# Moving the scaling of the attention probabilities from VectorE to ScalarE in a two-layer NSA and GLA decoder step

## The chip, the cores and the metric

One core of a Trainium2 chip runs the program. The metric is the device time of one execution in microseconds; each kernel is run several times and the median counts. Names of engines: TensorE (PE in the profile; PEld is its weight load), VectorE (DVE), ScalarE (ACT), GpSimd (POOL), SyncE (SP).

## The reference

The reference is one inference step of a decoder trunk with two layers, for a prompt of 256 tokens and 8 sample rows with caches of 256 positions. Each layer runs native sparse attention (NSA: a compressed, a selected and a window branch, 8 heads of 64 in 2 groups) and gated linear attention (GLA) beside each other, merges them by gates, and follows with an MLP; each sub-layer ends in a layer norm. All is fp32. The part that the change touches is the softmax of the prompt's selected and window branches, and the gate that each branch is multiplied by:

```python
def masked_softmax(s, mask):
    s = jnp.where(mask, s.astype(jnp.float32), -jnp.inf)
    m = jnp.max(s, axis=-1, keepdims=True)
    p = jnp.exp(s - jnp.where(jnp.isfinite(m), m, 0.0))
    return p / jnp.maximum(jnp.sum(p, axis=-1, keepdims=True), 1e-30)
...
    g = jax.nn.sigmoid(nsa_g.reshape(B, T, NSA_GROUPS, NSA_HPG, 3))
    o_nsa = g[..., 0:1] * o_cmp + g[..., 1:2] * o_sel + g[..., 2:3] * o_win
```

With 256 keys every block is selected, so the selected branch is causal attention over all earlier rows.

## The kernel before

Each engine has its own instruction stream, written out by hand, with semaphores between the streams; an engine works strictly in the order written. `Steps` counts events of one kind per layer, and `Banks` hands out pairs of PSUM banks in a planned order: a bank is filled by TensorE (`ready`) and must be emptied (`done`) before the name two places later in the plan can be filled. There are four such pairs: `acc` for the projections, `tb` for transposes, `sc` for scores, `ob` for outputs of attention. `link` makes an engine wait for the completion of its own instruction, where the next one reads its result; `LINKS` holds how many such waits VectorE and ScalarE have in a layer.

In each layer the projections run first, then the work on the compressed keys and the caches, then the mixing loop `for k in range(9)`, written once in each engine's stream, and then the merging, output and MLP products. The change lies in the mixing loop. The prompt's attention is cut into 16 units in a layer: unit u is one head and one tile t = u // 8 of 128 queries, and holds both branches over 128 (t + 1) keys. Iteration k handles units 2k and 2k + 1:

- TensorE: `scores(k)` fills two `sc` banks; `prob_tr` transposes the probabilities of the two units of iteration k - 1; a gate projection (`gate_chunk`, 24 matmuls); `values(k - 1)` multiplies the transposed probabilities by the values into a bank `o{k-1}`; then pieces of the sample rows' attention and of GLA, which differ from iteration to iteration; up to k = 5 a second gate projection.
- VectorE: `unit_max` twice (mask, maximum, negated maximum into the small tile `st`); `prob_in` twice (copies transposed probabilities into `PT`); in iteration 5 `compressed_in`, in 2 and 5 `gla_factors`; `unit_prob` twice; a weight split `split_gate_lo` (L1563) for a later gate projection; the copies and products of the small pieces (`sample_probs_in` in iteration 1, `sample_rows_in` L1848 and `state` in 3, `head_norm(0)` in 6); another split.
- ScalarE: `unit_exp` twice, which writes the exponentials of both branches into `PS` and their sums into `st`; `gate_sigmoid`, three passes, the first (L1206) empties the bank of a gate projection; `pair_out(k - 1)` (L1370) empties the bank of the values into `onT`; small pieces (`sample_values` in iteration 2, `rms_squares`, `decays`; `sample_outputs` L1314 in iteration 7 empties the bank `gos` into `go_sb`); the high parts of weights `split_gate_hi` (L1215).

The order of the `ob` banks matters: `o0, o1, so, o2, o3, go00, go01, o4, o5, o6, gos, go10, go11, o7`, two banks in turn. `gla_values(0)` in iteration 4 takes `go00` and `go01`, and `go01` needs `o3` emptied by `pair_out(3)`. `gla_values(1)` in iteration 7 takes `go10` and `go11`, and `go11` needs `gos` emptied by `sample_outputs`.

`unit_prob` (L1735 to L1743) does four steps per unit: the reciprocal of both sums (L1740), its product with the gates (L1741), and the scaling of the probabilities of each branch in place in `PS` (L1742, L1743), the last of which releases `prob_tr` through `u_prob`.

Of the kernel before, what the change touches and what calls it, by code (L numbers as in the profile page):

```python
# [15 lines left out]
ALU = mybir.AluOpType  # L16
ACT = mybir.ActivationFunctionType
# [78 lines left out]


STORES = 13
LINKS = (233, 34)


def build(nc, A, O):
# [43 lines left out]
    with ExitStack() as ctx:  # L146
        def sb(name, shape, dt=F32):
            return ctx.enter_context(nc.sbuf_tensor(name, shape, dt))
# [4 lines left out]
        def sem(name):  # L153
            return ctx.enter_context(nc.semaphore(name))
# [96 lines left out]
        gates = sb("gates", [128, 3, 24])  # L251
# [8 lines left out]
        PS = sb("PS", [128, 2, 2, 256])  # L260
# [4 lines left out]
        st = sb("st", [128, 2, 8])  # L265
# [61 lines left out]
        act_link = Steps(sem("act_link"), 0)  # L327
        DVE_LINKS, ACT_LINKS = LINKS
        dve_link.per, act_link.per = DVE_LINKS, ACT_LINKS
# [26 lines left out]
        u_max = Steps(sem("u_max"), 16)  # L356
        u_exp = Steps(sem("u_exp"), 16)
        u_prob = Steps(sem("u_prob"), 16)
        s_qz = Steps(sem("s_qz"), 1)
        s_keys = Steps(sem("s_keys"), 7)  # L360
        s_max = Steps(sem("s_max"), 1)
# [789 lines left out]
        def _(act):  # L1151
            A_ = nc.scalar.activation
# [42 lines left out]
            for l in range(LAYERS):  # L1195
# [75 lines left out]
                def gate_sigmoid(i):  # L1271

                    m = mgT[:, i, :]
                    evac(f"mg{i}", m, ACT.Exp, scale=-1.0)
                    act.wait_ge(acc.done, acc.emptied(l, f"mg{i}"))
                    link(A_(m, m, ACT.Ln, bias=1.0))
                    A_(m, m, ACT.Exp, scale=-1.0).then_inc(mg_sig.sem, 1)
# [17 lines left out]
                def unit_exp(u):  # L1295
                    n = 128 * (u // 8 + 1)
                    act.wait_ge(u_max.sem, u_max.at(l, u + 1))
                    if u >= 2:
                        act.wait_ge(tb.ready, tb.filled(l, f"pt{u - 2}"))
                    b = sc.bank(f"sc{u}")  # L1300
                    A_(PS[:, u % 2, 0, 0:n], b[:, 0:n], ACT.Exp, scale=SCALE, bias=st[:, u % 2, 2:3],
                       accum_out=st[:, u % 2, 4:5]).then_inc(u_half.sem, 1)
                    A_(PS[:, u % 2, 1, 0:n], b[:, 256:256 + n], ACT.Exp, scale=SCALE, bias=st[:, u % 2, 3:4],
                       accum_out=st[:, u % 2, 5:6]).then_inc(sc.done, 1)

                def sample_values():

                    act.wait_ge(ob.ready, ob.filled(l, "so"))
                    A_(so_sb, ob.bank("so")[:, 0:256].rearrange("p (a n) -> p a n", a=2), ACT.Copy).then_inc(ob.done, 1)

                def sample_outputs():

                    act.wait_ge(ob.ready, ob.filled(l, "gos"))
                    A_(go_sb, ob.bank("gos")[:, :], ACT.Copy).then_inc(ob.done, 1)  # L1314

                def log_decays():

                    act.wait_ge(tb.done, tb.emptied(l, "la2"))
                    link(A_(lla[:, :, :], xla[:, :, :], ACT.Abs))
                    link(A_(lla[:, :, :], lla[:, :, :], ACT.Exp, scale=-1.0))  # L1320
                    A_(lla[:, :, :], lla[:, :, :], ACT.Ln, bias=1.0).then_inc(la_e.sem, 1)

                def decays(t):
                    if t == 1:
                        act.wait_ge(g_q.sem, g_q.at(l, 1))
                        act.wait_ge(tb.done, tb.emptied(l, "U01"))
                    act.wait_ge(sc.ready, sc.filled(l, f"gB{t}"))
                    B = sc.bank(f"gB{t}")[:, :].rearrange("p (h m n) -> p h m n", h=2, m=2)
                    link(A_(EB[:, 0, :, :], B[:, :, 0, :], ACT.Exp))
                    link(A_(EB[:, 1, :, :], B[:, :, 1, :], ACT.Exp))  # L1330
                    A_(EB[:, 2, :, :], B[:, :, 1, :], ACT.Exp, scale=-1.0).then_inc(sc.done, 1)

                def decays_after(t):
                    act.wait_ge(tb.done, tb.emptied(l, f"aft{t}"))
                    A_(kd, kd, ACT.Exp).then_inc(g_ea.sem, 1)

                def rms_squares(i):
                    n = 512 if i < 2 else 32
                    c0, m = TG[i]
                    if i > 0:  # L1340
                        act.wait_ge(sc.ready, sc.filled(l, f"rms{i - 1}"))
                    if i == 2:
                        act.wait_ge(tb.done, tb.emptied(l, "gost"))
                        A_(osq[:, 0:n].rearrange("p (h s) -> p h s", h=4), ogT[:, :, c0:c0 + m], ACT.Square).then_inc(r_sq.sem, 1)
                        return
                    for h2 in range(2):
                        name = f"go{i}{h2}"
                        act.wait_ge(ob.ready, ob.filled(l, name))
                        o = ob.bank(name)[:, 0:n // 2].rearrange("p (h t) -> p h t", h=2)
                        ins = A_(osq[:, 0:n].rearrange("p (h t) -> p h t", h=4)[:, h2:4:2, :], o, ACT.Square)  # L1350
                        if h2 == 0:
                            link(ins)
                        else:
                            ins.then_inc(r_sq.sem, 1)
                        A_(ogT[:, h2:4:2, c0:c0 + m], o, ACT.Copy).then_inc(ob.done, 1)
# [11 lines left out]
                def pair_out(p):  # L1367

                    act.wait_ge(ob.ready, ob.filled(l, f"o{p}"))
                    A_(onT[:, p % 4, 128 * (p // 4):128 * (p // 4) + 128], ob.bank(f"o{p}")[:, 0:128], ACT.Copy).then_inc(ob.done, 1)  # L1370

                for k in range(9):
                    if k < 8:
                        unit_exp(2 * k)
                        unit_exp(2 * k + 1)
                    if k < 8:
                        gate_sigmoid(2 * k + 2 if k < 7 else 15)
                    if 1 <= k < 8:
                        pair_out(k - 1)
                    if k == 0:  # L1380
                        log_decays()
                    elif k == 1:
                        act.wait_ge(tb.done, tb.emptied(l, "elas"))
                        A_(ela[:, :, :], ela[:, :, :], ACT.Exp, scale=1.0 / TAU).then_inc(ela_d.sem, 1)
                        decays(0)
                        decays_after(0)
                    elif k == 2:
                        sample_values()
                    elif k == 4:
                        rms_squares(0)  # L1390
                        decays(1)
                        decays_after(1)
                    elif k == 5:
                        rms_scale(0)
                    elif k == 7:
                        sample_outputs()
                        rms_squares(1)
                    elif k == 8:
                        rms_scale(1)
                        rms_squares(2)  # L1400
                        pair_out(7)
                    if 2 * k + 16 < GATES:
                        split_gate_hi(2 * k + 16)
                    if k < 6:
                        gate_sigmoid(2 * k + 3)
                    if 2 * k + 17 < GATES:
                        split_gate_hi(2 * k + 17)
# [82 lines left out]
        def _(dve):  # L1490
            V = nc.vector
# [53 lines left out]
            for l in range(LAYERS):  # L1545
                links = [0]

                def link(ins):

                    links[0] += 1  # L1550
                    ins.then_inc(dve_link.sem, 1)
                    dve.wait_ge(dve_link.sem, dve_link.at(l, links[0]))
# [136 lines left out]
                for i in range(3):  # L1689
                    b = tr_in(f"vcmp{i}")  # L1690
                    n = min(4, 9 - 4 * i)
# [43 lines left out]
                def unit_prob(u):  # L1735
                    t, c, g = u // 8, (u % 8) // 2, u % 2
                    n, h = 128 * (t + 1), 4 * g + c
                    dve.wait_ge(u_half.sem, u_half.at(l, u + 1))
                    dve.wait_ge(sc.done, sc.emptied(l, f"sc{u}"))
                    link(V.reciprocal(st[:, u % 2, 4:6], st[:, u % 2, 4:6]))  # L1740
                    link(V.tensor_tensor(st[:, u % 2, 6:8], st[:, u % 2, 4:6], gates[:, t, 3 * h + 1:3 * h + 3], ALU.mult))  # L1741
                    link(V.tensor_scalar(PS[:, u % 2, 0, 0:n], PS[:, u % 2, 0, 0:n], st[:, u % 2, 6:7], None, ALU.mult))  # L1742
                    V.tensor_scalar(PS[:, u % 2, 1, 0:n], PS[:, u % 2, 1, 0:n], st[:, u % 2, 7:8], None, ALU.mult).then_inc(u_prob.sem, 1)  # L1743

                def compressed_in(t):
                    if t == 1:
# [326 lines left out]
```

## Time and profile before

| | |
|---|---|
| time, median of 3 runs | 1055.88 us (1053.91 to 1056.93) |
| the profiled execution | 1057.43 us, its span 1055.7 us |
| mean granted clock of TensorE | 0.965 |
| mixing loop, layer 0 | about 165 to 279 us of the span |
| mixing loop, layer 1 | about 671 to 785 us of the span |

A timeline row gives the start of an instruction in us from the span's start, its length, engine, line, operation, what it writes and reads, and in brackets how long its engine had been idle before it and which instruction released it. Instructions of one engine overlap a little, so an instruction may start before the one ahead has ended. The granted clock is given as a share of TensorE's full clock of 2.4 GHz.

### The profile page before, as it was taken

What the parts mean: (1) busy time and instruction counts of PE and PEld (TensorE: products, weight loads), DVE (VectorE), ACT (ScalarE), POOL (GpSimd) and SP (SyncE); (2) the same over time, 40 slices, a digit from 0 to 9 for tenths busy, and PEclk for the clock granted to TensorE, in tenths of its full rate; (3) what the DMA queues carried; (4) which work ended last, traced back from release to release, by engine and by line L of the source; (5) the groups of instructions that cost most, each with busy time, mean ns of one, the idle gap of its engine ahead of it and who ended that gap; (6) DMA issues with size and microseconds to landing.
All of it is one profiled execution on the core that took longest, in us unless ns stands there. A gap on an engine that the chain in (4) does not pass through costs nothing.

```text
span 1055.7 us, 18713 instructions
## 1 busy us (share of the span) xinstructions
PE 948.2 (90%) x7551; PEld 873.7 (83%) x7551; DVE 672.9 (64%) x1267; ACT 498.6 (47%) x982; POOL 136.2 (13%) x204
## 2 busy tenths in 40 slices
PE   2898998989897999999979889999889799999993
PEld 1887777877797999999978777887769799999992
DVE  5457668768677776544464766866867676754434
ACT  3432335554556666443453232555456665643432
POOL 5001721000103000001230153200010300000110
PEclk9999998989998999999989999999999899999997
DMA  9485952222343565555747594322235445655521
GB/s 245 117 212 167 217 194 80 82 80 56 110 160 120 163 197 169 191 176 184 186 120 214 158 236 166 108 68 73 75 90 173 142 141 179 194 168 198 166 76 41
DMA packets 159224, 155.55 MB, mean 147 GB/s; under 512 B 21282, under 2 KB 154754, under 8 KB 159074
## 3 DMA queue, kind: packets, MB, share of 16 engines
q1 hardware_dynamic: 155634, 142.44, 46.2%
q0 software_dynamic: 3504, 11.91, 3.7%
q8 instruction: 60, 0.98, 0.4%
q14 instruction: 26, 0.21, 0.1%
HBM read 149.27 MB, written 9.24 MB: 150 GB/s over the span
## 4 chain that ended last, share of the span: by engine, by line
PE 73%; DVE 15%; ACT 4%; issue 3%; SPq 3%; DMA 2%; POOL 0%; ACTq 0%; DVEq 0%
PE acc L677 18%; PE acc L678 18%; PE acc L679 18%; PE tr L617 3%; PE sc L805 3%; PE acc L654 2%; DVE wlo L1518 1%; DVE st L1732 1%; DVE wlo L1563 1%; SPq L450 1%; DMA PS<-in_cache_win_kv 1%; PE sc L850 1%; PE acc L691 1%; DVE PT L1757 1%; PE acc L693 1%
## 5 line engine op out<-in xcount | busy, mean ns | idle before, releaser
L1518 DVE TENSOR_TENSOR wlo<-wt,whi 128x1024 fp32r<-128x1024 f32 x176 | 212.4, 1244 | 111.0 <-ACT whi L1169 109.6
L1169 ACT ACTIVATE whi<-wt 128x1024 fp32r<-128x1024 f32 x176 | 176.7, 1048 | 96.0 <-PE acc L679 72.0
L677 PE MATMUL acc<-big_parts,whi 128*128 128x264 f32 x704 | 200.7, 285 | 1.1 <-DVE wlo L1518 0.7
L678 PE MATMUL acc<-big_parts,whi 128*128 128x264 f32 x704 | 199.6, 283 | 0.0
L679 PE MATMUL acc<-big_parts,wlo 128*128 128x264 f32 x704 | 199.4, 283 | 0.0
L679 PE MATMUL acc<-x_parts,wlo 128*128 128x264 f32 x576 | 167.9, 292 | 0.0
L677 PE MATMUL acc<-h_parts,whi 128*128 128x264 f32 x480 | 136.4, 284 | 1.0 <-DVE wlo L1518 1.0
L678 PE MATMUL acc<-h_parts,whi 128*128 128x264 f32 x480 | 136.0, 283 | 0.0
L679 PE MATMUL acc<-h_parts,wlo 128*128 128x264 f32 x480 | 135.9, 283 | 0.0
L677 PEld LDWEIGHTS acc<-big_parts,whi 128*128 128x128 f32 x704 | 132.6, 188 | 2.3 <-DVE wlo L1518 1.5
L678 PEld LDWEIGHTS acc<-big_parts,whi 128*128 128x128 f32 x704 | 132.6, 188 | 0.1
L679 PEld LDWEIGHTS acc<-big_parts,wlo 128*128 128x128 f32 x704 | 132.0, 188 | 0.0
L679 PEld LDWEIGHTS acc<-x_parts,wlo 128*128 128x128 f32 x576 | 113.2, 197 | 0.0
L677 PE MATMUL acc<-x_parts,h_parts 128*128 128x264 f32 x352 | 108.0, 307 | 4.8 <-DVE wlo L1563 4.8
L678 PE MATMUL acc<-x_parts,h_parts 128*128 128x264 f32 x352 | 103.2, 293 | 0.0
L1206 ACT ACTIVATE onT<-acc 128x264 f32<-128x264 f32 x96 | 37.4, 390 | 126.9 <-PE acc L679 116.0
L677 PEld LDWEIGHTS acc<-h_parts,whi 128*128 128x128 f32 x480 | 90.4, 188 | 1.4 <-DVE wlo L1518 1.4
L678 PEld LDWEIGHTS acc<-h_parts,whi 128*128 128x128 f32 x480 | 90.5, 188 | 0.0
L679 PEld LDWEIGHTS acc<-h_parts,wlo 128*128 128x128 f32 x480 | 90.0, 187 | 0.0
L1206 ACT ACTIVATE BIG<-acc 128x264 f32<-128x264 f32 x68 | 26.2, 388 | 109.2 <-PE acc L679 99.9
L677 PEld LDWEIGHTS acc<-x_parts,h_parts 128*128 128x128 f32 x352 | 69.9, 199 | 7.3 <-DVE wlo L1563 5.7
L1563 DVE TENSOR_TENSOR wlo<-wt,h_parts 128x1024 fp32r<-128x1024 f32 x40 | 48.9, 1227 | 39.6 <-ACT h_parts L1215 39.5
(320 smaller groups left out, 1764.6 us busy)
## 6 DMA issues: line engine op xcount, KB each, us to landing
wt<-in_mlp_w SPq DMA_DIRECT2D x64, 1024.0 KB, 5.3
wt<-in_w_in SPq DMA_DIRECT2D x34, 1024.0 KB, 5.4
wt<-in_w_out SPq DMA_DIRECT2D x8, 1024.0 KB, 5.3
BIG<-in_cache_nsa_kv SPq DMA_DIRECT2D x24, 256.0 KB, 5.1
wt<-in_w_in SPq DMA_DIRECT2D x16, 256.0 KB, 4.5
wt<-in_w_nsa_up SPq DMA_DIRECT2D x16, 256.0 KB, 3.9
wt<-in_w_gla_up SPq DMA_DIRECT2D x8, 512.0 KB, 4.9
out_win_kv_sample<-in_cache_win_kv POOLq DMA_DIRECT2D x2, 2040.0 KB, 12.9
```

The costliest lines, as they stand in the source:

```text
L450: sp.dma_start(stg[s % 3][64 * pg:64 * pg + 64, :, :], src).then_inc(cache_in[s % 3].sem, 16)
L617: return nc.tensor.transpose(out, in_, cst[p0:p0 + np_, C_ID + p0:C_ID + p0 + np_])
L654: ins = mm(bank[0:m, 0:NT], w(k, n), mv(k), start=(first and k == 0), stop=(last and k == kn - 1))
L677: mm(bank[:, 0:NT], w[0](k0 + k, n), hi(k0 + k), start=(first and k == 0), stop=False)
L678: mm(bank[:, 0:NT], w[0](k0 + k, n), lo(k0 + k), start=False, stop=False)
L679: ins = mm(bank[:, 0:NT], w[1](k0 + k, n), hi(k0 + k), start=False, stop=(last and k == kn - 1))
L691: mm(o, w[0](k, n), hi(k), start=(k == 0), stop=False)
L805: mm(b[:, 0:270], wk, rows, start=(lp == 0), stop=(lp == 15))
L1169: A_(whi[hi_buf(t)][:, 4 * a:4 * a + 4, :], wt[slot_of(l, t)][:, 1024 * a:1024 * a + 1024].rearrange("p (k n) -> p k n", k=4), ACT.Copy).t ...
L1206: A_(dst, acc.bank(name)[0:m, 0:NT], func, **kw).then_inc(acc.done, 1)
L1518: V.tensor_tensor(wlo[slot_of(l, t)][:, 4 * a:4 * a + 4, :], wt[slot_of(l, t)][:, 1024 * a:1024 * a + 1024].rearrange("p (k n) -> p k n", ...
L1563: V.tensor_tensor(wlo[slot_of(l, t)][:, :, cols], wt[slot_of(l, t)][:, :].rearrange("p (k n) -> p k n", k=KD)[:, :, cols], gate_hi(e), ALU ...
```

## The change

VectorE's `unit_prob` keeps the reciprocal and the product with the gates and signals a new counter, `u_rec`. The two scalings of `PS` become a new function of ScalarE, `unit_scale`, two activations with function Copy and a per-partition scale from `st`; the last releases `prob_tr` through `u_prob` as before. In the stream of ScalarE both units' scalings stand directly behind both units' exponentials and ahead of `gate_sigmoid`. VectorE has two waits on itself fewer per unit (233 to 201 in a layer), ScalarE one more (34 to 50).

```diff
-LINKS = (233, 34)
+LINKS = (201, 50)
...
+        u_rec = Steps(sem("u_rec"), 16)
...
+                def unit_scale(u):
+                    n = 128 * (u // 8 + 1)
+                    act.wait_ge(u_rec.sem, u_rec.at(l, u + 1))
+                    link(A_(PS[:, u % 2, 0, 0:n], PS[:, u % 2, 0, 0:n], ACT.Copy, scale=st[:, u % 2, 6:7]))
+                    A_(PS[:, u % 2, 1, 0:n], PS[:, u % 2, 1, 0:n], ACT.Copy, scale=st[:, u % 2, 7:8]).then_inc(u_prob.sem, 1)
...
                     if k < 8:
                         unit_exp(2 * k)
                         unit_exp(2 * k + 1)
+                        unit_scale(2 * k)
+                        unit_scale(2 * k + 1)
                     if k < 8:
                         gate_sigmoid(2 * k + 2 if k < 7 else 15)
...
                     link(V.reciprocal(st[:, u % 2, 4:6], st[:, u % 2, 4:6]))
-                    link(V.tensor_tensor(st[:, u % 2, 6:8], st[:, u % 2, 4:6], gates[:, t, 3 * h + 1:3 * h + 3], ALU.mult))
-                    link(V.tensor_scalar(PS[:, u % 2, 0, 0:n], PS[:, u % 2, 0, 0:n], st[:, u % 2, 6:7], None, ALU.mult))
-                    V.tensor_scalar(PS[:, u % 2, 1, 0:n], PS[:, u % 2, 1, 0:n], st[:, u % 2, 7:8], None, ALU.mult).then_inc(u_prob.sem, 1)
+                    V.tensor_tensor(st[:, u % 2, 6:8], st[:, u % 2, 4:6], gates[:, t, 3 * h + 1:3 * h + 3], ALU.mult).then_inc(u_rec.sem, 1)
```

## Rows read from the trace of the kernel before

**Rows 1.** The page: busy us by engine, and the chain that ended last
```profile
PE 948.2 (90%) x7551; PEld 873.7 (83%) x7551; DVE 672.9 (64%) x1267; ACT 498.6 (47%) x982; POOL 136.2 (13%) x204
...
PE 73%; DVE 15%; ACT 4%; issue 3%; SPq 3%; DMA 2%; POOL 0%; ACTq 0%; DVEq 0%
```

**Rows 2.** Table by stretch: busy us of each engine, mixing loop of layer 0
```profile
core 0: us, PE busy (x) PEld busy (x) DVE busy (x) ACT busy (x) POOL busy (x), PEclk, DMA share, GB/s
165.00:279.30 114.30, 101.64 (x939) 85.42 (x940) 84.34 (x236) 61.13 (x162) 4.02 (x6) 0.93 0.27 76
```

**Rows 3.** Timeline of VectorE in iteration 1 of layer 0
```profile
182.00 0.29 DVE L1742 TENSOR_SCALAR PS<-PS,st 128x128 f32<-128x128 f32 x1
...
182.52 0.16 DVE L1740 RECIPROCAL st<-st 128x2 f32<-128x2 f32 x1
...
183.43 1.22 DVE L1563 TENSOR_TENSOR wlo<-wt,h_parts 128x1024 fp32r<-128x1024 f32 x1
184.57 0.42 DVE L1775 COPY PTs<-tr 128x256 f32<-128x256 f32 x1
```

**Rows 4.** Groups by line and form, ScalarE: count, busy us, mean ns
```profile
L1444 ACT ACTIVATE hT<-hT,lv 128x264 f32<-128x264 f32 x32 | 15.6, 504 | 5.5 <-DVE hT L1977 5.5
...
L1335 ACT ACTIVATE BIG<-BIG 128x256 f32<-128x256 f32 x4 | 1.6, 412 | 0.1
...
L1290 ACT ACTIVATE CS<-CS 128x120 f32<-128x120 f32 x4 | 1.2, 303 | 1.5 <-DVE CS L1708 1.5
```

**Rows 5.** Timeline of TensorE in iteration 1 of layer 0
```profile
183.45 0.22 PE L617 MATMUL tr<-cst,C 64*15 64x64 f32 x1
...
185.38 0.26 PE L617 MATMUL tr<-cst,xla 8*128 8x8 f32 x2 [1.39 <-DVE PTcs L1776]
```

**Rows 6.** Timelines of TensorE and VectorE in iteration 3 of layer 0
```profile
207.84 0.44 PE L617 MATMUL tr<-cst,PTs 128*128 128x128 f32 x2
...
209.70 0.65 PE L974 MATMUL tr<-BIG 64*64 64x128 f32 x8 [0.83 <-DVE onT L1848]
...
209.12 0.52 DVE L1848 COPY onT<-tr 64x16 f32<-64x16 f32 x4
```

**Rows 7.** Timelines of VectorE, ScalarE and TensorE in iteration 4 of layer 0
```profile
222.20 0.35 DVE L1742 TENSOR_SCALAR PS<-PS,st 128x256 f32<-128x256 f32 x1
...
222.86 0.16 DVE L1740 RECIPROCAL st<-st 128x2 f32<-128x2 f32 x1
...
222.18 0.39 ACT L1206 ACTIVATE mgT<-acc 128x264 f32<-128x264 f32 x1
...
223.38 0.26 ACT L1370 ACTIVATE onT<-o 128x128 f32<-128x128 f32 x1
...
223.74 1.13 PE L984 MATMUL o<-BIG 128*128 128x128 f32 x8 [0.67 <-ACT onT L1370]
```

**Rows 8.** Timelines of the three engines in iterations 6 and 7 of layer 0
```profile
256.04 1.11 DVE L1840 SCALAR_TENSOR_TENSOR Sst<-Sst,ela,tr 128x128 f32<-128x128 f32 x4
...
262.03 0.39 ACT L1206 ACTIVATE mgT<-acc 128x264 f32<-128x264 f32 x1
...
264.96 0.60 ACT L1314 ACTIVATE BIG<-o 128x512 f32<-128x512 f32 x1 [0.75 <-PE o L1022]
...
262.43 0.43 PE L874 MATMUL o<-cv 15*64 15x128 f32 x4 [1.58 <-DVE PT L1757]
...
265.66 1.13 PE L984 MATMUL o<-BIG 128*128 128x128 f32 x8 [0.76 <-ACT BIG L1314]
```

**Rows 9.** Timeline of ScalarE in iteration 2 of layer 0
```profile
199.76 0.38 ACT L1309 ACTIVATE PTs<-o 128x256 f32<-128x256 f32 x1 [4.09 <-PE o L919]
```

**Rows 10.** Table by stretch (columns as in rows 2), and TensorE's pause in layer 1
```profile
210.80:217.40 6.60, 6.60 (x38) 6.03 (x32) 2.98 (x8) 0.00 (x0) 0.00 (x0) 0.50 0.00 0
...
233.20:235.50 2.30, 0.00 (x0) 0.00 (x0) 2.20 (x7) 1.85 (x8) 0.00 (x0) 1.00 1.01 255
235.50:239.00 3.50, 3.44 (x29) 3.21 (x30) 3.15 (x7) 0.37 (x2) 0.00 (x0) 1.00 0.28 94
...
692.00:695.40 3.40, 3.40 (x15) 3.14 (x14) 0.64 (x2) 2.51 (x5) 0.00 (x0) 0.51 0.00 0
...
691.00 0.26 PE L617 MATMUL tr<-cst,xla 8*128 8x8 f32 x2 [1.40 <-DVE PTcs L1776]
```

## The prediction

> **What bounds the kernel now.** I read the busy shares first, then the chain of work that ended last. TensorE is busy 90% of the span and carries 73% of the chain; VectorE carries 15%, ScalarE 4% [rows 1]. The whole change lies in the mixing loop `for k in range(9)`, which runs once in each of two layers. So the next view is the table of busy time over that stretch: of 114.3 us TensorE works 101.6, VectorE 84.3 and ScalarE 61.1, and the mean granted clock is 0.93 [rows 2]. Both layers look alike to 0.3 us. TensorE therefore sets the time, and the question for each part of the change is which of its few waits (12.7 us a layer) gets shorter or longer. The timelines of the three engines, iteration by iteration, answer that. I write k for the loop index; units 0 to 7 are 128 wide (k = 0 to 3), units 8 to 15 are 256 wide (k = 4 to 7).
>
> **What VectorE loses.** Per unit two scalings go. Width 128: the first scaling starts at 182.00 and the next unit's reciprocal at 182.52, so 0.52 us a unit [rows 3]. Width 256: 222.20 to 222.86, 0.66 us [rows 7]. Over 32 units that is 16 x 0.52 + 16 x 0.66 = 18.9 us of VectorE time, some 0.1 more per unit where the gate product no longer waits for itself. It counts only where TensorE waits for something that VectorE does behind `unit_prob`.
>
> **What ScalarE gains.** 64 scalings from SBUF to SBUF with a per-partition operand. No row has just this form. The nearest is line 1444, SBUF to SBUF with such an operand: 504 ns for 264 columns. Lines 1335 and 1290, without one, give 412 ns for 256 and 303 ns for 120 columns, a slope of 0.80 ns a column [rows 4]. So with the operand 504 - 136 x 0.80 = 0.395 us at width 128 and 0.498 at 256; without it 0.31 and 0.41. I take the upper pair, which is nearest in source and operand, and keep the lower as the other end. Neither end can be negative: work is added to this engine. A pair of units adds four, about 1.5 us at width 128 and 1.9 at 256 after overlap, 28.5 us busy in all.
>
> **Where they stand in the queue.** The scalings follow the pair's four exponentials, wait for `u_rec`, and stand ahead of `gate_sigmoid`, `pair_out` and all else in the iteration. Who waits for those on TensorE decides.
>
> Iteration 0: the gate's evacuation is 0.7 us late and the next ScalarE work waits for VectorE anyway. Nothing. Iteration 2: VectorE does `gla_factors` before `unit_prob`, so ScalarE stands still for some 1.8 us; behind that its next needed copy waits 4.09 us for TensorE [rows 9], which covers it. Iteration 5 has the same stall behind `compressed_in` and `gla_factors`; the late work is an evacuation whose bank is needed an iteration later. Nothing, unless that cover shrinks below the 1.8 us.
>
> Iteration 1, a gain. TensorE stood idle 1.39 us until VectorE had copied PTcs; that copy follows `unit_prob`, a 1.2 us weight split (183.43) and the PTs copy (184.57) [rows 3, 5]. VectorE arrives 1.1 us sooner, but the transposes that PTs needs end only at 183.45 + 0.22 = 183.67 [rows 5]. So PTs starts at about 183.72 rather than 184.57: 0.85 us gained.
>
> Iteration 3, a gain. TensorE waits 0.83 us for onT L1848, which follows `unit_prob` and a split; what it reads is ready at 207.84 + 0.44 = 208.28, and it started at 209.12 [rows 6]. It can start about 208.35: 0.75 us gained, 0.08 of the wait left.
>
> Iteration 4, a loss. `gla_values(0)` needs the bank that `pair_out(3)` empties; TensorE already waits 0.67 us for it (onT L1370, 223.38) [rows 7]. VectorE's reciprocals are ready by 222.2 and 222.7, so the four wide scalings run back to back from 222.21 and end near 224.18; the gate's evacuation moves from 222.18 to about 224.09, and everything behind it by 1.9 us (1.57 with the short scaling). The pause becomes 2.6 us.
>
> Iterations 6 and 7, a small loss. VectorE leaves `unit_prob` 1.5 us sooner in iteration 6, but the sample states wait for TensorE (the state update started at 256.04 and can start at 255.63), so `unit_max(14)` and the probabilities that TensorE waits 1.58 us for come only 0.4 us sooner. In iteration 7 ScalarE's evacuation moves from 262.03 to 264.05, the copy go_sb L1314 from 264.96 to about 265.44 (with 0.42 + 0.46 + 0.33 + 0.19 of gate and `pair_out` work between), and TensorE, which waits for that copy, starts `gla_values(1)` at 266.14 instead of 265.66 [rows 8]: 0.5 us lost net (0.1 with the short scaling).
>
> Sum per layer: -0.85 - 0.75 + 1.9 + 0.5 = +0.8 us, or +0.1 with the short scaling. Two layers: +1.6 (0.2 to 1.6). The profiled execution took 1057.4 us against a median of 1055.9, so I add the sum to the median: 1057.5.
>
> **The clock, which the sum leaves out.** Behind two of the pauses that shrink the granted clock fell to 0.50, the lower level of 1.2 GHz: 6.6 us after iteration 3's in layer 0, and 3.4 us after iteration 1's in layer 1, where the pause is 1.40 us [rows 10]. There is a third of 3.5 us, after iteration 3's in layer 1. TensorE was busy throughout them, so at 2.4 GHz each would take half: they cost 3.3, 1.7 and 1.75, 6.75 in all. But a 2.3 us pause without any matmul in iteration 5 was followed by the full clock [rows 10], in both layers. So a pause alone doesn't decide it, and iteration 4's pause of 2.6 us, between short matmuls, may or may not drop the clock. I count lost and new stretches as even.
> The Trainium skill ("TensorE: Matmul & The Clock Gate", the section on the HAM clock gate) says the clock is granted by how busy TensorE has recently been. By that rule the longer pause should be the likelier to lower it, which speaks for the slower rival below; in this trace the 2.3 us pause did not.
>
> **Rivals.** *The clock comes back:* the shorter pauses of iterations 1 and 3 end the three low stretches and iteration 4 makes no new one. 1057.5 - 6.75 = 1050.8 for all three; about 1053 for two. For it: the clock fell at three of the four such places (not after iteration 1 of layer 0), and the pauses there nearly vanish or shrink by more than half. Against it: the thin matmuls around them stay.
> *The clock falls in iteration 4 (slower):* the pause before `gla_values(0)` grows from 0.67 to 2.6 us behind narrow matmuls. If the clock falls after it as after iteration 3, that costs 1.7 to 3.3 us a layer, so 3.4 to 6.6: 1060.9 to 1064.1. It decides at one such stretch in either layer with the others kept (1059.2). For it: shorter pauses of 0.83 and 1.40 us did this. Against it: iteration 5.
> *Everything is hidden:* VectorE's gains and ScalarE's delays both fall into waits that I placed wrongly. 1055.9. For it: the sum is a difference of parts larger than itself.
> *ScalarE becomes the bound:* the 28.5 us all lie on the path, less the 3.2 gained: 1081. Against it: ScalarE is busy 61 of 114 us [rows 2] and waits for TensorE in most iterations.
> The Trainium skill ("ScalarE: Activation LUTs", the rules for kernel authors) sends multiplications to VectorE and not to ScalarE. That speaks against the change, and this last rival is what it would come to; here the rows give 0.35 us on VectorE against an estimated 0.50.
>
> **How the numbers follow.** Forecast (+1.6) 0.48; hidden 0.11; the clock comes back 0.13; the clock falls in iteration 4 0.24; ScalarE bound 0.04. The first two lie within 0.3% (3.2 us, about what a measurement can tell here): same 0.59, faster 0.13, slower 0.28. The range runs from 1052, which leaves out only the case that nearly all low stretches go, to 1062, inside the two-layer case of the falling clock; outside are about 0.1 on each side.
>
> **What would show it.** Right, if TensorE's wait for PTcs falls from 1.4 to about 0.5 us, the wait for onT L1848 from 0.83 to about 0.1, the wait for onT L1370 rises from 0.67 to about 2.5, and the wait for go_sb from 0.76 to about 1.6, in both layers, with wide scalings at 0.41 to 0.50 us. Wrong, if the wait in iteration 4 stays below 1.5 us (the scalings are cheaper or overlap more), if TensorE starts to wait for the gate's evacuations in iterations 2 or 5, or if low-clock stretches come or go in numbers; then the clock decides and not the sum.

## The result and the profile after

The changed kernel takes 1062.47 us (median of four, 1061.23 to 1063.32); the kernel before, on the same chip, 1055.51 (1053.91 to 1056.93). The ratio is 1.0065, interval 1.005 to 1.008: 7.0 us slower, 0.5 us above the top of the predicted range. In the following, a difference is between medians, and against the kernel before it is with runs of that kernel on the same chip (medians 1055.0 to 1055.7). Differences against the changed kernel go across chips. What is read from a trace comes from one execution of each kernel: the two profiled here took 1061.23 and 1057.43 us and are only 3.8 us apart.

The page of the changed kernel, busy us by engine and then the chain that ended last, answers to [rows 1]:

```profile
PE 953.1 (90%) x7551; PEld 876.7 (83%) x7551; DVE 651.7 (62%) x1203; ACT 522.8 (49%) x1046; POOL 136.7 (13%) x204
...
PE 77%; DVE 13%; ACT 5%; issue 3%; DMA 1%; SPq 1%; POOL 0%; ACTq 0%; DVEq 0%
```

The 64 scalings went from one engine to the other as intended: VectorE executes 64 instructions fewer and is busy 21 us less, ScalarE 64 more and 24 us more. TensorE does the same 7551 matmuls and is busy 4.9 us longer. It holds 77% of the chain, against 73%. This points to TensorE and not to the two engines that exchanged the work.

The table by stretch over the mixing loops, from the first matmul of `scores(0)` to the first matmul of the product that follows the loop (line 654 before, 655 after); first the kernel before, then the changed one, layer 0 and layer 1 each (columns as in [rows 2], whose stretch ends some 4 us later):

```profile
core 0: us, PE busy (x) PEld busy (x) DVE busy (x) ACT busy (x) POOL busy (x), PEclk, DMA share, GB/s
165.39:275.41 110.02, 97.75 (x930) 82.38 (x930) 80.52 (x230) 57.46 (x156) 4.02 (x6) 0.95 0.27 76
671.46:781.11 109.65, 97.37 (x930) 82.06 (x930) 80.50 (x230) 57.57 (x156) 4.02 (x6) 0.95 0.27 75
...
163.28:273.52 110.24, 97.10 (x929) 81.46 (x930) 70.95 (x198) 69.74 (x188) 4.01 (x6) 0.95 0.27 76
669.35:784.89 115.54, 102.81 (x929) 86.04 (x930) 71.08 (x198) 69.94 (x188) 4.01 (x6) 0.90 0.27 75
```

Layer 0's loop grew by 0.2 us and layer 1's by 5.9. Layer 1's has 5.4 us more busy time of TensorE for the same matmuls, at a granted clock of 0.90 instead of 0.95.

The new scalings, ScalarE's groups by line and form (count, busy us, mean ns, then idle before them and what ended it):

```profile
L1311 ACT ACTIVATE PS<-PS,st 128x256 f32<-128x256 f32 x16 | 8.1, 508 | 0.5
L1310 ACT ACTIVATE PS<-PS,st 128x256 f32<-128x256 f32 x16 | 8.0, 500 | 9.1 <-DVE st L1750 9.1
...
L1311 ACT ACTIVATE PS<-PS,st 128x128 f32<-128x128 f32 x16 | 6.4, 402 | 0.5
L1310 ACT ACTIVATE PS<-PS,st 128x128 f32<-128x128 f32 x16 | 6.3, 393 | 3.9 <-DVE st L1750 3.5
```

TensorE's waits in layer 1's loop (line that waits, what it waits for: us in total, times, longest):

```profile
PE o L985 <- ACT onT L1377: 2.6, 1, 2.6
...
PE o L985 <- ACT BIG L1321: 1.6, 1, 1.6
PE o L875 <- DVE PT L1764: 1.4, 1, 1.4
...
PE tr L618 <- DVE PTcs L1783: 0.5, 1, 0.5
```

These are the four waits that the prediction works with: before `gla_values(0)` in iteration 4 (0.67 us before, [rows 7]), before `gla_values(1)` in iteration 7 (0.76, [rows 8]), iteration 7's wait for probabilities (1.58, [rows 8]) and the wait for PTcs in iteration 1 (1.39, [rows 5]). The wait for the onT copy in iteration 3 (0.83, [rows 6]) is no longer in the list. Layer 0's list has the same longest waits in these four places.

How the pause of iteration 4 comes about, timeline of ScalarE and TensorE in layer 1 (start, us, line, tile, count, idle before and its releaser):

```profile
722.77 0.51 ACT L1311 ACTIVATE PS<-PS,st 128x256 f32<-128x256 f32 x1
...
723.18 0.49 ACT L1310 ACTIVATE PS<-PS,st 128x256 f32<-128x256 f32 x1
723.71 0.51 ACT L1311 ACTIVATE PS<-PS,st 128x256 f32<-128x256 f32 x1
724.12 0.37 ACT L1207 ACTIVATE mgT<-acc 128x264 f32<-128x264 f32 x1
724.52 0.42 ACT L1277 ACTIVATE mgT<-mgT 128x264 f32<-128x264 f32 x1
724.98 0.42 ACT L1278 ACTIVATE mgT<-mgT 128x264 f32<-128x264 f32 x1
725.30 0.26 ACT L1377 ACTIVATE onT<-o 128x128 f32<-128x128 f32 x1
725.66 1.13 PE L985 MATMUL o<-BIG 128*128 128x128 f32 x8 [2.57 <-ACT onT L1377]
...
727.78 2.07 PE L957 MATMUL sc<-cst,xla 128*128 128x256 f32 x4
```

The scalings run without a gap, then the gate's evacuation and its two steps, and only then the 0.26 us copy that empties the bank for TensorE. The last line shows something that the sum of the prediction doesn't hold: four matmuls of line 957, which start 2.1 us after the end of the pause, take 2.07 us. In iteration 1 of the same execution (start 182.15) the same four took 1.13 us. The clock has dropped, and the table by stretch says for how long. Its first two lines run from early in iteration 0 to iteration 4's pause, the next two lie behind that pause, the last in iteration 7:

```profile
core 0: us, PE busy (x) PEld busy (x) DVE busy (x) ACT busy (x) POOL busy (x), PEclk, DMA share, GB/s
167.20:217.80 50.60, 46.78 (x485) 39.74 (x483) 35.67 (x101) 38.03 (x105) 0.00 (x0) 1.00 0.29 84
675.80:726.40 50.60, 46.19 (x480) 39.27 (x480) 34.64 (x95) 36.43 (x97) 0.00 (x0) 1.00 0.29 85
...
218.10:224.90 6.80, 6.52 (x28) 5.20 (x30) 0.42 (x1) 2.71 (x10) 0.00 (x0) 0.50 0.01 2
...
726.70:736.90 10.20, 10.20 (x51) 8.72 (x51) 3.20 (x8) 3.83 (x9) 0.00 (x0) 0.50 0.01 2
774.50:781.30 6.80, 6.80 (x36) 4.30 (x35) 2.37 (x8) 1.91 (x5) 3.82 (x6) 0.50 0.26 58
```

Granted clock 0.50, the level of 1.2 GHz, for 6.8 us in layer 0 and 10.2 us in layer 1, both from about the start of `gla_values(0)` on (218.38 and 725.66). TensorE is busy in nearly all of it, so at 2.4 GHz it would take half: 3.3 and 5.1 us lost. The stretches behind iterations 1 and 3 that [rows 10] show of before are gone. The last line is a third new one: it starts 1.8 us after the start of layer 1's `gla_values(1)`, behind iteration 7's longer pause, and costs 3.4 us.

```profile
772.69 1.13 PE L985 MATMUL o<-BIG 128*128 128x128 f32 x8 [1.61 <-ACT BIG L1321]
```

### The profile page after: what moved, and what is told of

The parts are those of the page before. It is cut to its first block, busy times and chain, and to the rows that moved or that the text cites. A ratio compares the mean times of both kernels' runs of the same rounds, so it can differ in the third digit from the quotient of the medians.

```text
span 1059.5 us, 18713 instructions
## 1 busy us (share of the span) xinstructions
PE 953.1 (90%) x7551; PEld 876.7 (83%) x7551; DVE 651.7 (62%) x1203; ACT 522.8 (49%) x1046; POOL 136.7 (13%) x204
## 4 chain that ended last, share of the span: by engine, by line
PE 77%; DVE 13%; ACT 5%; issue 3%; DMA 1%; SPq 1%; POOL 0%; ACTq 0%; DVEq 0%
PE acc L678 19%; PE acc L679 18%; PE acc L680 18%; PE tr L618 3%; PE sc L806 3%; PE acc L655 3%; PE acc L692 1%; DVE wlo L1527 1%; DVE BIG L1643 1%; PE sc L851 1%; PE acc L693 1%; PE acc L694 1%; DVE st L1741 1%; PE tr L1009 1%; PE o L881 1%
## 5 line engine op out<-in xcount | busy, mean ns | idle before, releaser
L678 PE MATMUL acc<-x_parts,h_parts 128*128 128x264 f32 x352 | 105.7, 300 | 4.8 <-DVE wlo L1572 4.8
L679 PE MATMUL acc<-x_parts,h_parts 128*128 128x264 f32 x352 | 101.4, 288 | 0.0
```

The costliest lines, as they stand in the source:

```text
L678: mm(bank[:, 0:NT], w[0](k0 + k, n), hi(k0 + k), start=(first and k == 0), stop=False)
L679: mm(bank[:, 0:NT], w[0](k0 + k, n), lo(k0 + k), start=False, stop=False)
```

## Experiments

Three theories stood against each other. *Clock* (Theory 1 in the texts below): the longer pause in iteration 4 lowers TensorE's clock behind it, and costs more than its length. *Direct* (Theory 2): the change costs what its waits cost, +1.6 us, and the rest is chance from run to run. Theory 3: scalings cost time on ScalarE wherever they stand. Each of the twelve kernels makes, fills or removes one pause or several. "Direct" below is the sum of the four terms of the prediction that a kernel keeps (iteration 1: -0.85, iteration 3: -0.75, iteration 4: +1.9, iteration 7: +0.5 of a predicted, 0.85 of a measured lengthening), times two layers. For a single iteration I use the measured lengthening of the wait.

**Undo iteration 4's delay alone.** ScalarE still scales all units, but in iteration 4 behind `pair_out`:

```
-                        unit_scale(2 * k)
-                        unit_scale(2 * k + 1)
+                        if k != 4:
+                            unit_scale(2 * k)
+                            unit_scale(2 * k + 1)
 ...
                         pair_out(k - 1)
+                    if k == 4:
+                        unit_scale(2 * k)
+                        unit_scale(2 * k + 1)
```

> The changed kernel, with the four scalings of iteration 4 moved behind pair_out(3) in ScalarE's stream; all other iterations as changed. Theory 1 (the lengthened pause ahead of gla_values(0) lowers TensorE's clock, and that is most of the loss): the pause goes back to 0.7 us, no low-clock stretch follows iteration 4, and the time falls by the 1.9 us of direct delay in each of two layers and by the clock besides, some 7 to 9 us: 1053 to 1056. Theory 2 (only the direct delay counts, the clock comes and goes by itself): minus 3.8, 1058 to 1060. Theory 3 (the scalings cost on ScalarE wherever they stand): no change, 1061 to 1063.

Measured: 1051.33 us (1049.73 to 1054.51), before 1055.31, ratio 0.9962 (0.9948 to 0.9976). That is below the range that I had expected from the clock. Against the changed kernel it is 11.1 us, for a wait that is 1.9 us shorter in each layer (back at 0.7). The direct 3.8 us leave 7.3 to explain. The table by stretch shows the clock at 1.00 behind `gla_values(0)`, where it had been 0.50:

```profile
core 0: us, PE busy (x) PEld busy (x) DVE busy (x) ACT busy (x) POOL busy (x), PEclk, DMA share, GB/s
214.00:228.00 14.00, 13.32 (x116) 11.21 (x112) 8.04 (x21) 11.31 (x30) 0.00 (x0) 1.00 0.27 76
231.60:235.00 3.40, 3.40 (x17) 2.98 (x18) 2.59 (x6) 0.27 (x2) 0.00 (x0) 0.50 0.27 88
722.00:734.00 12.00, 10.41 (x90) 8.47 (x90) 6.54 (x17) 9.60 (x26) 0.00 (x0) 1.00 0.22 59
736.80:740.20 3.40, 3.40 (x18) 3.40 (x17) 3.23 (x11) 0.71 (x2) 0.00 (x0) 0.50 0.02 8
```

The two low stretches that are there lie behind iteration 5's pause, which in the profile of before had none.

**Make the pause without the change.** In the kernel before, four ScalarE copies that nobody reads stand ahead of `gate_sigmoid` in iteration 4:

```
+                    if k == 4:
+                        for i in range(4):
+                            link(A_(rr[:, 0:256], cst[:, C_ID:C_ID + 256], ACT.Copy, scale=epsc))
                     if k < 8:
                         gate_sigmoid(2 * k + 2 if k < 7 else 15)
```

> The kernel before, with four copies of 256 columns with a per-partition scale (some 2.1 us, nobody reads the result) put on ScalarE ahead of gate_sigmoid in iteration 4 only; VectorE keeps all scalings. Theory 1: the pause ahead of gla_values(0) becomes 2.7 us, a low-clock stretch follows in each layer, and the time rises by 2 x 2.1 and by the clock's 3 to 6: 1062 to 1066. Theory 2: plus 4.2, 1059 to 1060. Theory 3 (it is the scalings and not the pause): below 1058.

Measured: 1065.39 us (1062.55 to 1066.32), ratio 1.0081 (1.0051 to 1.0111): +10.1 by the medians, +8.5 by the ratio. TensorE's wait and the table by stretch behind it, layer 0 and layer 1:

```profile
PE o L984 <- ACT onT L1370: 2.8, 1, 2.8
```

```profile
227.80:231.20 3.40, 3.40 (x13) 2.27 (x12) 0.16 (x1) 2.18 (x7) 0.00 (x0) 0.50 0.02 5
733.00:743.20 10.20, 10.20 (x51) 8.52 (x50) 3.19 (x8) 3.83 (x9) 0.00 (x0) 0.50 0.01 2
```

The wait is 2.1 us longer in each layer, 4.2 direct; the execution is 8.5 to 10.1 longer. Nothing else of the change is in this kernel, so a pause here costs at least about twice its length.

**Fill the pause.** In the changed kernel, matmuls whose product nobody reads stand ahead of `gla_values(0)`, ten or seven of them:

```
-                    bs = [take(ob, f"go{t}{h2}") for h2 in range(2)]
+                    bs = [take(ob, f"go{t}0")]
+                    if t == 0:
+                        for i in range(7):
+                            mm(bs[0][:, 256:512], ones, cst[:, C_CAUS:C_CAUS + 256], start=True, stop=True, skip_group_check=True)
+                    bs.append(take(ob, f"go{t}1"))
```

> The changed kernel, with ten matmuls (128 x 128 by 256 columns, about 0.27 us each) whose result nobody reads, put on TensorE between the two takes of gla_values(0) in iteration 4, so that they run in the pause there and end about when it ends. The direct delay stays as it is. Theory 1: the pause is filled, the clock doesn't fall after it, and the time falls by the clock's share alone: 3 to 6 us, 1056 to 1060. Theory 2: nothing is gained, 1061 to 1064. Theory 3: nothing is gained.

Ten: 1059.46 us (1057.1 to 1063.5), ratio 1.0043 (1.0026 to 1.006). Ten take 4.4 us and last some 1.8 us longer than the pause in each layer, so this kernel pays 3.6 us that the changed one doesn't, and is still 3.0 faster.

> As warm4 with seven matmuls instead of ten, since the ten took 3.45 us and outlasted the pause by about 1.8 us in each layer; seven take 2.4. Theory 1: the direct delay alone is left, and the time is 2 to 4 us below warm4 and 5 to 7 below the changed kernel: 1055 to 1058. Theory 2 (clock irrelevant): as the changed kernel, 1061 to 1063.

Seven take 3.1 us, and not the 2.4 that I expected: 1057.53 us, ratio 1.0026 (1.0003 to 1.0048), with a wide spread over ten runs (1052.25 to 1066.74). The filler and the stretch behind it in layer 1, and the table by stretch over iteration 4 of both layers:

```profile
719.41 3.29 PE L983 MATMUL o<-cst 128*128 128x256 f32 x14
...
722.53 1.05 PE L989 MATMUL o<-BIG 128*128 128x128 f32 x8
```

```profile
214.00:226.00 12.00, 12.00 (x96) 10.33 (x96) 5.58 (x18) 9.07 (x26) 0.00 (x0) 1.00 0.29 84
722.00:738.00 16.00, 13.62 (x114) 11.76 (x112) 9.81 (x23) 7.84 (x21) 0.00 (x0) 1.00 0.24 67
```

ScalarE's copy comes as late as in the changed kernel, and TensorE even starts `gla_values(0)` 0.5 us later than that copy allows. Yet no low clock follows, and 4 to 5 of the 7 us are gone. The profiled execution was the fastest of the ten, so its rows show the favourable case; the median carries the verdict. This tells the clock theory from a delay that some other engine would suffer.

**All traces at this one place.** The profiled executions of all fourteen kernels show whether the clock falls behind iteration 4's pause, that is, within 2 us of the start of `gla_values(0)`:

| pause ahead of `gla_values(0)` | kernels | falls, of places |
|---|---|---|
| 2.57 to 2.83 us, empty | the change, idle copies, second half, iteration 4 only | 8 of 8 |
| 0.67 or 0.68 us, empty | before and seven others | 0 of 16 |
| filled with ten or seven matmuls | the two fillers | 0 of 4 |

The lines of two kernels that are not shown elsewhere, layers 0 and 1 each: the second half, and the ten fillers from ahead of `gla_values(0)` (222.20 and 731.02) on:

```profile
227.80:231.20 3.40, 3.40 (x14) 2.40 (x16) 0.42 (x1) 2.64 (x8) 0.00 (x0) 0.50 0.00 0
736.40:746.60 10.20, 10.20 (x48) 8.63 (x49) 3.19 (x8) 3.87 (x10) 0.00 (x0) 0.50 0.01 2
...
219.00:234.00 15.00, 12.62 (x95) 10.71 (x94) 6.50 (x16) 8.86 (x24) 0.00 (x0) 1.00 0.19 48
728.00:743.00 15.00, 12.62 (x96) 10.71 (x95) 6.68 (x16) 8.86 (x25) 0.00 (x0) 1.00 0.21 51
```

Iteration 7's pause is a weaker case: at 1.5 to 1.6 us it was followed by a fall at the same distance in 2 of 12 places, at 0.76 us in none of 16.

**Move iteration 7's scalings too**, behind `sample_outputs()`:

```
+                        if k not in (4, 7):
+                            unit_scale(2 * k)
+                            unit_scale(2 * k + 1)
 ...
                         sample_outputs()
+                        unit_scale(2 * k)
+                        unit_scale(2 * k + 1)
```

> As late4, and the four scalings of iteration 7 moved behind sample_outputs as well. Theory 1: the wait for go_sb in iteration 7 falls from 1.6 to 0.76 us; by the direct delay another 0.8 us in each layer, and perhaps a low-clock stretch at the loop's end: 1051 to 1055, and 1.6 to 5 us below late4. Theory 2: 1.6 us below late4. Theory 3: no change, 1061 to 1063.

Measured: 1047.99 us (1046.19 to 1048.66), ratio 0.9927 (0.99 to 0.9954). This is the fastest kernel of the study, below the range expected, 7.3 us faster than before and 14.5 faster than the change as made. It has all 64 scalings on ScalarE, which answers Theory 3. ScalarE's queue in iteration 4 and TensorE's waits, layer 0:

```profile
216.08 0.39 ACT L1207 ACTIVATE mgT<-acc 128x264 f32<-128x264 f32 x1
...
217.29 0.26 ACT L1377 ACTIVATE onT<-o 128x128 f32<-128x128 f32 x1
217.44 0.50 ACT L1310 ACTIVATE PS<-PS,st 128x256 f32<-128x256 f32 x1
```

```profile
PE o L985 <- ACT BIG L1321: 0.8, 1, 0.8
PE o L985 <- ACT onT L1377: 0.7, 1, 0.7
```

The copy that empties the bank goes first, the scalings after it, and both waits are back where they were in before [rows 7, 8].

**All iterations late.** As above, for every k:

> As late47, with the scalings of every iteration moved behind pair_out (in iteration 7 behind sample_outputs). Theory 1: the stalls of ScalarE in iterations 2 and 5 that this removes were hidden, so nothing changes against late47: 1046 to 1050. Rival: those stalls cost time too, 2 or more below late47. A loss against late47 would say that probabilities which come later are waited for in some iteration.

Measured: 1048.89 us (1048.26 to 1051.13), ratio 0.9941 (0.9924 to 0.9958), within its spread of the last one. Moved together with those of iterations 1, 3 and 6, the scalings of iterations 0, 2 and 5 cost nothing that this can tell, as the prediction had it.

**The change in half of the iterations.** ScalarE scales only in k = 0 to 3, or only in k = 4 to 7; VectorE does the others as before:

```
+                        if k < 4:
                             unit_scale(2 * k)
                             unit_scale(2 * k + 1)
```

> ScalarE scales the units of iterations 0 to 3 only; those of 4 to 7 stay with VectorE as before. Theory 1 (TensorE's pauses, and the clock after them): only the gains are left, 1.6 us less pause in each layer (iterations 1 and 3) and fewer low-clock stretches behind them: 4 to 7 us under the kernel before, 1048 to 1052. Theory 2 (direct waits only): minus 3.2, 1052 to 1053. Theory 3 (ScalarE pays for each scaling wherever it stands): above 1055.

> ScalarE scales the units of iterations 4 to 7 only; those of 0 to 3 stay with VectorE as before. Theory 1: only the losses are left, pauses 1.9 us longer in iteration 4 and 0.8 in iteration 7, with low clock behind them: plus 2 x 2.4 and 4 to 7 of clock, 1064 to 1068, and the two halves' differences from the kernel before add up to the change's 7 within 2. Theory 2: plus 4.8, 1060. Theory 3: above 1058.

Measured: 1049.23 us (1047.6 to 1050.84), ratio 0.994 (0.9922 to 0.9958) for the first half, and 1068.16 (1064.37 to 1070.37), 1.0111 (1.0083 to 1.0138) for the second, before 1055.67. The gains are -6.4 where the two shorter waits give -3.2; the losses +12.5 where the two longer ones give +4.8 to +5.5. Together +6.1, near the change's +7.0. So gain and loss were both on the path, and both came out at two to two and a half times their direct size.

**The change in one iteration only**, before 1055.0:

> ScalarE scales the units of iteration 1 only. Theory 1 (TensorE's pauses and the clock behind them): the pause for PTcs falls from 1.4 to 0.5 us in both layers, minus 1.7 direct, and a low-clock stretch behind it that some executions have goes: 1 to 4 us under the kernel before. Theory 2 (direct waits only): minus 1.7.

Iteration 1: 1051.95 us (1050.3 to 1053.03), ratio 0.9967 (0.9956 to 0.9978): -3.1, direct -1.7.

> ScalarE scales the units of iteration 3 only. Theory 1: the pause of 0.83 us before the second state update goes, minus 1.5 direct, and the low-clock stretches behind it (both layers had one in the profile of before, 3.3 and 1.75 us dear) become rarer: 3 to 6 us under the kernel before. Theory 2: minus 1.5.

Iteration 3: 1052.7 us (1050.25 to 1056.78), ratio 0.9983 (0.997 to 0.9996): -1.8 to -2.3 (by the ratio or by the medians), direct -1.5. Here I had expected 3 to 6 in all, with fewer low stretches. In the profile the ones behind iteration 3 are gone, but others stand behind iteration 1 and iteration 5 in both layers.

> ScalarE scales the units of iteration 4 only. Theory 1: pause 2.6 instead of 0.67 us, plus 3.8 direct and 4 to 7 of clock: 8 to 11 over the kernel before, as pause4 without any scaling moved. Theory 2: plus 3.8.

Iteration 4: 1064.58 us (1064.04 to 1066.05), ratio 1.0096 (1.0082 to 1.0111): +9.6, direct +3.8. It equals the kernel with the four idle copies, and the stretches behind the pause look alike:

```profile
224.40:234.60 10.20, 10.20 (x51) 8.52 (x51) 3.20 (x8) 3.83 (x9) 0.00 (x0) 0.50 0.01 2
736.40:739.80 3.40, 3.40 (x14) 2.27 (x13) 0.12 (x1) 2.15 (x7) 0.00 (x0) 0.50 0.00 0
```

> ScalarE scales the units of iteration 7 only. TensorE's pause for go_sb grows from 0.76 to about 1.6 us (no VectorE gain from iteration 6 here): plus 1.8 direct by Theory 2; by Theory 1 besides that 1 to 3 of clock at the loop's end. The four single iterations add up to the change's plus 7 within 3 us if the parts don't act on each other.

Iteration 7: 1060.96 us (1056.81 to 1064.13), ratio 1.0065 (1.0051 to 1.008): +6.0, direct +1.7, more than I had expected. Its runs spread over 7 us, and the profiled one was the fastest of the six (1056.81). It shows no fall right behind the longer pause.

**Direct and clock in one account.** For each profiled execution I take the two loops between the marks of the table by stretch above (219.7 us in before). In pieces of a quarter us I add (1 - granted clock) x TensorE's busy time, which is the time lost to the lower level: 10.7 us in before, 16.6 in the changed kernel. The columns are differences to before in us; the last is of medians.

| kernel | direct | clock | sum | growth of the loops, profiled | measured |
|---|---|---|---|---|---|
| the change | +1.6 | +5.9 | +7.5 | +6.1 | +7.0 |
| iteration 4 only | +3.8 | +7.2 | +11.0 | +10.1 | +9.6 |
| idle copies in iteration 4 | +4.2 | +7.5 | +11.7 | +11.1 | +10.1 |
| second half | +4.8 | +6.5 | +11.3 | +11.2 | +12.5 |
| iteration 7 only | +1.7 | +1.1 | +2.8 | +2.5 | +6.0 |
| iteration 3 only | -1.5 | -0.5 | -2.0 | -2.1 | -2.3 |
| iteration 1 only | -1.7 | -1.2 | -2.9 | -2.9 | -3.1 |
| first half | -3.2 | -2.2 | -5.4 | -5.4 | -6.4 |
| late in 4 | -2.2 | -2.3 | -4.5 | -4.6 | -4.0 |
| late in 4 and 7 | -3.2 | -2.9 | -6.1 | -6.8 | -7.3 |
| all late | -3.2 | -3.2 | -6.4 | -7.1 | -6.8 |
| ten fillers | +5.2 | +2.6 | +7.8 | +5.0 | +4.2 |
| seven fillers | +2.6 | -5.1 | -2.5 | -2.5 | +1.9 |

Within a trace, direct and clock give the growth of the loops to 1.4 us in all kernels but the ten fillers (2.8 off, not explained). The growth of one execution's loops in turn comes within 1.3 us of the medians' difference in all but two. These are iteration 7 only and the seven fillers, where the profiled execution was the fastest of its kernel. Direct times alone would put the change at +1.6 and the idle copies at +4.2.

## Why the prediction was wrong

Point by point:

- *VectorE loses some 19 us, ScalarE gains 28.5.* The page has 21 and 24; the rows of the scalings add up to 28.8, and neighbours overlap. The scalings' durations were 393 and 402 ns at width 128 and 500 and 508 at 256, against 395 and 498: the row with a per-partition operand was the right neighbour.
- *Iteration 1:* the wait for PTcs was to fall to about 0.5: it is 0.5. *Iteration 3:* 0.83 to about 0.1: gone. *Iteration 4:* 0.67 to 2.6: 2.57. *Iteration 7:* 0.76 to about 1.6: 1.6, with the wait for probabilities 0.1 to 0.2 us shorter instead of 0.4. Iterations 0, 2 and 5 cost nothing, which the kernel with all scalings late bears out.
- *The sum, +0.8 us a layer:* the waits came as worked out, but for iteration 7, whose +0.5 was nearer +0.7. The sum is a part of the result, but not the part that decides.
- *"I count lost and new stretches as even"* is the step that failed: it put the clock's term at nothing, and between the marks above the clock took 5.9 us more than before. The stretches behind iterations 1 and 3 went, 6.8 us, as the rival that the clock comes back had it. New ones came behind iteration 4 in both layers, 8.4 us, as the slower rival had it, and one behind iteration 7, 3.4 us, a place where no new stretch had been considered. The rest, 0.9 us, is at the start of the loops. The medians bear this out: behind its direct cost, iteration 4 alone costs 5.8 us more, while iterations 1 and 3 alone give back 1.4 and 0.8.
- *The slower rival's 1060.9 to 1064.1* holds the measured 1062.5, but partly by luck. It kept the old stretches and put 3.4 to 6.6 us behind iteration 4; the old ones went, and the new ones cost 11.8.
- *"A pause alone doesn't decide it"* is the reading that led there. I set iteration 5's 2.3 us without a matmul, followed by the full clock in both layers [rows 10], against the slower rival. That was one execution. In the kernel with iteration 4's scalings late, low clock follows iteration 5 in both layers. Of the 20 places in all traces where the clock had stayed full behind iteration 4, it fell behind iteration 5 in 11. One profile's full clock was weak evidence that this place is safe, and none that another is.

I gave the slower rival 0.24 and set the range's end inside its two-layer case. The last sign of being wrong that the prediction named, low stretches that come or go in numbers, is the one that appeared. Its own rows, three drops behind pauses of 0.83 and 1.40 us [rows 10], were worth more than the one counterexample.

The rule that I quoted from the Trainium skill ("TensorE: Matmul & The Clock Gate", the section on the HAM clock gate), a clock granted by how busy TensorE has recently been, agrees with what these runs show: the filled pause keeps 1.00, the same pause left empty is followed by 0.50. The rule was the better guide here. The other rule from the Trainium skill ("ScalarE: Activation LUTs", the rules for kernel authors), multiplications to VectorE, is about the time per element. The trace agrees in direction: a scaling of 256 columns took 0.35 us on VectorE [rows 7] and 0.50 on ScalarE. It didn't decide the time: with iterations 4 and 7 behind the evacuations, the same 64 scalings on ScalarE gain 7.3 us.

Two things stay open. The four single iterations add up to +9.6 + 6.0 - 3.1 - 2 = +10.5 us, the change to +7.0; iteration 6's small gain for VectorE isn't among them, and low stretches move when another pause comes or goes, but how much each of these accounts for wasn't separated. And iteration 7's delay costs 6.0 us alone, of which its one trace explains 2.8, while undoing it after iteration 4's gave 3.3 (1051.33 to 1047.99): the runs don't say how it comes to more.

## What to carry to other kernels

Work that is moved to another engine's queue delays all that stands behind it there. Look for the small copy that empties a bank for the engine that sets the time, and put the moved work behind it: here the same 64 scalings made the kernel 0.65% slower ahead of such copies and 0.7% faster with those of two iterations behind them. In a loop like this one, a pause of TensorE may cost more than its length (here 3.8 us of pause cost 9.6), and where a profile shows the clock falling behind short pauses, treat one place without a fall as a sample of one.

## What the runs showed of the hardware

Pauses of TensorE of 0.83 us [rows 6] to 2.8 us were followed by low stretches of 3.4 to 10.2 us, several times the pause. At one place, ahead of `gla_values(0)`, an empty pause of 2.6 to 2.8 us was followed by 1.2 GHz in 8 of 8 places, one of 0.7 us in 0 of 16, and one filled with unread matmuls in 0 of 4. After the same pause the length of the low stretch differed between the two layers of one execution: 3.4 and 10.2 us with the idle copies, 10.2 and 3.4 with iteration 4 alone. So a pause's price is not fixed. The seven fillers of 128 x 128 by 256 columns took 3.1 us at the full clock, 0.44 us each.
